# Six places of a two-layer decoder step moved between neighbouring stages, on one core

## What was changed

1. Pooling sums: GpSimd does the last group's sums (`pooled_sums(3)`) ahead of `sample(6)`, not behind it.
2. Last restore: VectorE restores the last third of x in two halves, the first ahead of the last eviction of stage 2, when TensorE has finished the first half of the last unit's matmuls.
3. Pooled evictions: ScalarE does the first six of the twelve ahead of the last chunk's deviation.
4. Row sums at the load: ScalarE squares each token-major tile with an accumulating output; the 72 sum matmuls go. Square root and reciprocal are taken on a column per tile, and nine transposes after the second unit of stage 2 spread it over the partitions, from where VectorE copies it.
5. Sample merge: own scores, merged transposes and sample values are each one unit later on TensorE.
6. First low part: that of the first 344 tokens is made in two halves, and the first unit starts after one.

```diff
@@ GpSimd, stage 2
             sample(5)
+            pooled_sums(3)
             sample(6)
-            pooled_sums(3)
             pooled_means(3)
@@ ScalarE, stage 1
-            for i, (n, h) in enumerate(HALVES):
-                act.wait_ge(sem("x_t"), tile_at(n, h))
-                act.copy(gxh[:, part(h, n), TILES0[n][0]], raw_tile(n, h))
-                if 2 <= n < NPT and h == 0:
-                    act.wait_ge(sem("x_ss"), n - 1)
-                sq = sqn if n == NPT else sqt[n % 2][:, part(h, n), :]
-                act.activation(sq, raw_tile(n, h), ACT.Square).then_inc(sem("x_s"), 1)
+            def high(n):
+                for h in range(2 if n < NPT else 1):
+                    act.wait_ge(sem("x_t"), tile_at(n, h))
+                    act.copy(gxh[:, part(h, n), TILES0[n][0]], raw_tile(n, h)).then_inc(sem("x_s"), 1)
+
+            def token_sums(n):
+                rows = TILES0[n][1]
+                act.wait_ge(sem(f"x_in{min(n, NPT - 1) // 2}"), 32 if n < NPT - 2 else 48)
+                if n >= 2:
+                    act.wait_ge(sem("x_ss"), n - 1)
+                act.activation(sqt[n % 2][0:rows, :], xin[:, n, :] if n < NPT else xsin, ACT.Square,
+                               accum_out=ssc[0:rows, n:n + 1]).then_inc(sem("x_ss"), 1)
+
+            for n in range(NPT - 2):
+                high(n)
+                token_sums(n)
+            token_sums(NPT - 2)
+            high(NPT - 2)
+            token_sums(NPT - 1)
+            token_sums(NPT)
+            high(NPT - 1)
+            high(NPT)
@@ ScalarE, stage 3
+            pooled_scaled(range(0, 6))
             deviation(NC - 1)
-            for j in range(4 * NB):
-                ...
+            pooled_scaled(range(6, 4 * NB))
@@ VectorE, stage 2
             for b, c in enumerate(COLS0):
-                dve.wait_ge(sem("norm_rms"), b + 1)
-                dve.reciprocal(rstd[:, c], rstd[:, c]).then_inc(sem("norm_rstd"), 1)
+                dve.wait_ge(sem("x_t"), 2 * NPT + 3)
+                dve.tensor_copy(rstd[:, c], sums0[:, c]).then_inc(sem("norm_rstd"), 1)
...
-                if v >= NB * (OUT0 - IN0) - NB:
+                if NB * (OUT0 - IN0) - NB <= v < NB * (OUT0 - IN0) - 1:
                     restore(dve, slice(0, KD), b)
+                if v == NB * (OUT0 - IN0) - 2:
+                    dve.wait_ge(sem("in0_half"), 1)
+                    restore(dve, slice(0, KD // 2), NB - 1)
+                if v == NB * (OUT0 - IN0) - 1:
+                    restore(dve, slice(KD // 2, KD), NB - 1)
@@ VectorE, output projection of layer 1
-            for b in range(NB - 1):
-                outputs_low(b)
+            outputs_low(0, slice(0, KD // 2))
+            outputs_low(0, slice(KD // 2, KD))
+            outputs_low(1)
...
+            evict1(0)
             dve.wait_ge(sem("self_mm"), 1)
             step(dve.tensor_copy(sself, bank[4][0:R, 0:1]))
-            evict1(0)
@@ TensorE, stage 1
-                if n >= 1:
-                    tile_sums(n - 1)
...
-            tile_sums(NPT - 1)
-            pe.wait_ge(sem("x_v"), V_VEC)
-            tile_sums(NPT)
@@ TensorE, stage 2
+                if v == 2:
+                    pe.wait_ge(sem("x_v"), 2 * NPT + 2 + len(COLS1))
+                    for n, (c, rows) in enumerate(TILES0):
+                        mm = pe.transpose(sums0[:, c], rsc[0:rows, n:n + 1].to_broadcast([rows, P]), ident[0:rows, 0:rows])
+                    mm.then_inc(sem("x_t"), 1)
@@ TensorE, stage 3
-            pooled(range(2, 6))
+            pooled(range(2, 8))
             head_transposes(NC - 1)
-            pooled(range(6, 9))
+            pooled(range(8, 9))
@@ TensorE, output projection of layer 1
-                if v == 1:
+                if v == 2:
                     own_scores()
-                if v == 7:
+                if v == 8:
                     merged_transposes()
-                if v == 8:
+                if v == 9:
                     sample_values()
```

More of the change, by code:

```diff
@@ L236, in build @@
         tn = carve(M[:, M_COLS - 3 * T:])
-        sqt = [tn(KD, P) for _ in range(2)]
-        sqn = tn(KD, NS)
+        sqt = [tn(D) for _ in range(2)]
+        ssc, rsc = (M[:, M_COLS - (j + 1) * (NPT + 1):M_COLS - j * (NPT + 1)] for j in range(2))
         gxh = GR[:, :].rearrange("p (k t) -> p k t", k=KD)
@@ L575, in build @@
         COLS0 = (slice(0, 512), slice(512, SEQ), slice(SEQ, T))
+        COLS1 = ((P, slice(0, 4)), (P, slice(4, NPT)), (NS, slice(NPT, NPT + 1)))
         def tile_at(n, h):
@@ L860, in _ @@
         def _(act):
-            for i, (n, h) in enumerate(HALVES):
-                act.wait_ge(sem("x_t"), tile_at(n, h))
-                act.copy(gxh[:, part(h, n), TILES0[n][0]], raw_tile(n, h))
-                if 2 <= n < NPT and h == 0:
-                    act.wait_ge(sem("x_ss"), n - 1)
-                sq = sqn if n == NPT else sqt[n % 2][:, part(h, n), :]
-                act.activation(sq, raw_tile(n, h), ACT.Square).then_inc(sem("x_s"), 1)
+            def high(n):
[6 more added lines that the diff above has]
+                if n >= 2:
+                    act.wait_ge(sem("x_ss"), n - 1)
+                act.activation(sqt[n % 2][0:rows, :], xin[:, n, :] if n < NPT else xsin, ACT.Square,
[9 more added lines that the diff above has]
+            high(NPT)
             phase_end(act, 1)
-            for b, c in enumerate(COLS0):
-                act.wait_ge(sem("x_ss"), (4, 8, 9)[b])
-                act.activation(rstd[:, c], sums0[:, c], ACT.Sqrt, bias=epsc[:, 0:1], scale=1.0 / D).then_inc(sem("norm_rms"), 1)
+            act.wait_ge(sem("x_ss"), NPT + 1)
+            for rows, c in COLS1:
+                act.activation(rsc[0:rows, c], ssc[0:rows, c], ACT.Sqrt, bias=epsc[0:rows, 0:1], scale=1.0 / D).then_inc(sem("norm_rms"), 1)
             act.dma_start(sprow, a["state_pool"].rearrange("b r c -> (b r) c")).then_inc(sem("pool_in"), 16)
@@ L1018, in _, with pooled_scaled @@
             raw(NC - 1, 1)
-            deviation(NC - 1)
-            for j in range(4 * NB):
[L1021 to L1024, removed]
+            def pooled_scaled(units):
+                for j in units:
+                    g, b = divmod(j, NB)
+                    act.wait_ge(sem("pm_mm"), j + 1)
+                    act.activation(ups[:, g, blk(b)], bank[1 + j % 2][:, 0:TB], ACT.Copy, scale=gain(VROW["pool_scale"] + g))\
+                       .then_inc(sem("pm_ev"), 1)
+            pooled_scaled(range(0, 6))
+            deviation(NC - 1)
+            pooled_scaled(range(6, 4 * NB))
             phase_end(act, 3)
@@ L1241, in _ @@
             phase_end(dve, 1)
+            for b, (rows, c) in enumerate(COLS1):
+                dve.wait_ge(sem("norm_rms"), b + 1)
+                dve.reciprocal(rsc[0:rows, c], rsc[0:rows, c]).then_inc(sem("x_v"), 1)
             dve.memset(onesc, 1.0).then_inc(sem("scan_const"), 1)
@@ L1702, in _, with outputs_low @@
                     result(n - 2)
-            def outputs_low(b):
+            def outputs_low(b, k=slice(0, KD)):
                 dve.wait_ge(sem("o_hi"), b + 1)
-                dve.tensor_tensor(ol[:, :, blk(b)], oT[:, :, blk(b)], oh[:, :, blk(b)].bitcast(F32), ALU.subtract)\
+                dve.tensor_tensor(ol[:, k, blk(b)], oT[:, k, blk(b)], oh[:, k, blk(b)].bitcast(F32), ALU.subtract)\
                    .then_inc(sem("o_lo"), 1)
@@ L1748, in _ @@
             evict1(7)
+            evict1(8)
             dve.wait_ge(sem("self_mm"), 3)
             dve.tensor_copy(oT[:, :, SEQ:T], bank[7][:, 0:HA * NS].rearrange("p (h b) -> p h b", h=HA)).then_inc(sem("self_in"), 1)
-            evict1(8)
             dve.wait_ge(sem("self_in"), 9)
@@ L1785, in _ @@
             pe.wait_ge(sem("cst_in"), 16)
[L1786 to L1791, removed]
             pe.wait_ge(sem("const"), 3)
@@ L1834, in _ @@
                                        start=(k == 0 and c == 0), stop=(k == KD - 1 and c == 2))
+                    if v == NB * (OUT0 - IN0) - 1 and k == KD // 2 - 1:
+                        mm.then_inc(sem("in0_half"), 1)
                 mm.then_inc(sem("dense_mm"), 1)
@@ L2291, in output_unit @@
                 if v < NB - 1 or v == (NB - 1) * KD:
-                    pe.wait_ge(sem("o_lo"), b + 1)
+                    pe.wait_ge(sem("o_lo"), 1 if v == 0 else b + 2)
                 if v >= DBANKS:
@@ L2297, in output_unit @@
                 for k in range(KD):
+                    if v == 0 and k == KD // 2:
+                        pe.wait_ge(sem("o_lo"), 2)
                     for c, (w_, r) in enumerate(((wh, oh), (wh, ol), (wl, oh))):
```

## The program it belongs to

```python
def trunk(x, ml_state, pool_buf, past, pos0, p):
    for layer in range(DEPTH):
        h = rmsnorm(x, p['norm_mix'][layer])
        if layer % 2 == 0:
            y, ml_new, buf_new = mlstm_pool_mixer(h, ml_state, pool_buf, pos0, p)
        else:
            y, ckv_new, kpe_new = mla_mixer(h, past, pos0, p)      # latent attention over a paged cache
        x = x + y
        x = x + sqrelu_mlp(rmsnorm(x, p['norm_ffn'][layer]), p['w_up'][layer], p['w_down'][layer])
    return rmsnorm(x, p['norm_final']), ml_new, buf_new, ckv_new, kpe_new

def mlstm_pool_mixer(h, ml_state, pool_buf, pos0, p):
    z = h @ p['w_in0']                     # q, k, v, output gate, pooling input u, gates
    ...
    hm, c, n, m = mlstm_scan(q, k, v, ig, lf, ...)                 # 4 heads, chunk by chunk
    hp, new_buf = pool_mix(u, pool_buf, pos0, p['pool_w'], p['pool_scale'])
    y = jnp.concatenate([hm.astype(h.dtype), hp], axis=-1) @ p['w_out0']
    return y, (c, n, m), new_buf

def pool_mix(u, buf, pos0, pool_w, pool_scale):                    # windows 2, 4, 8, 16
    ...
        pooled = wsum / cnt[None, :, None] - uf[..., sl]
        outs.append(jnp.einsum('btc,cd->btd', pooled, pool_w[g].astype(F32)))
    y = jnp.concatenate(outs, axis=-1) * pool_scale.astype(F32)
    ...
```

## The kernel as it stood

| what | value |
| --- | --- |
| time, median of three runs | 2675.53 us |
| the profiled execution | 2684.95 us, span 2682.8 us |
| busy PE / DVE / ACT / POOL | 2601.0 / 1104.6 / 588.2 / 809.5 us |
| chain that ended last | PE 89%, DVE 6%, the others 1% or less each |
| stage 1 ends | 34.4 us after the span's start |
| stage 2 ends | 291.5 us |
| stage 3 ends | 357.3 us |
| output projection of layer 1 starts | 1830.8 us |

### Its profile

One profiled execution on the slowest core, in us unless ns is written; L12 is line 12 of the kernel. 1 busy time (PEld: TensorE's weight loads), 2 busy tenths in 40 slices (PEclk: granted clock), 3 DMA queues, 4 the chain that ended last, 5 costly groups with the idle time before them and its releaser, 6 DMA issues.

```text
span 2682.8 us, 42285 instructions
## 1 busy us (share of the span) xinstructions
PE 2601.0 (97%) x16925; PEld 2433.3 (91%) x16925; DVE 1104.6 (41%) x2047; ACT 588.2 (22%) x1290; POOL 809.5 (30%) x432
## 2 busy tenths in 40 slices
PE   8999789999999999999999998998999999999998
PEld 8999756999999999999677777777999999999998
DVE  4447733422222222254546444556742222222224
ACT  3003521210111011131234334552211001100113
POOL 1006601433333333323000001334453333333330
PEclk9999899999999999999999999998999999999999
DMA  3124300211111111111000003872121111111101
GB/s 98 48 56 149 111 28 24 87 48 44 45 44 47 47 47 47 39 55 28 23 17 21 20 17 135 271 269 66 55 64 48 48 47 47 47 47 47 47 23 63
DMA packets 191168, 168.65 MB, mean 63 GB/s; under 512 B 16036, under 2 KB 180134, under 8 KB 186829
## 3 DMA queue, kind: packets, MB, share of 16 engines
q1 hardware_dynamic: 172926, 115.33, 14.7%
q0 software_dynamic: 7584, 41.98, 4.5%
q10 hardware_dynamic: 10551, 9.83, 1.1%
HBM read 157.97 MB, written 9.36 MB: 62 GB/s over the span
## 4 chain that ended last, share of the span: by engine, by line
PE 89%; DVE 6%; DMA 1%; PEld 1%; ACT 1%; POOL 1%; issue 1%; PEldq 0%; SPq 0%; ACTq 0%; DVEq 0%; POOLq 0%
PE psum L1993 27%; PE psum L2009 26%; PE psum L509 9%; PE psum L1833 7%; PE psum L2033 3%; PE psum L2209 3%; PE psum L2159 2%; PE psum L2299 2%; PE psum L2221 1%; PE psum L2149 1%; PE psum L2244 1%; PE psum L2136 1%; DVE Zr L432 1%; PE psum L2140 1%; PE psum L2139 1%
## 5 line engine op out<-in xcount | busy, mean ns | idle before, releaser
L1509 DVE TENSOR_TENSOR X<-psum,X 128x344 f32<-128x344 f32 x384 | 197.7, 516 | 472.6 <-PE psum L2009 472.6
L1993 PE MATMUL psum<-Gr,Mr 128*128 128x344 f32 x1536 | 366.7, 320 | 0.8 <-DVE Zr L432 0.8
L2009 PE MATMUL psum<-Zr 128*128 128x344 f32 x2304 | 365.9, 320 | 1.2 <-DVE X L1509 1.2
L2009 PE MATMUL psum<-Zr,Mr 128*128 128x344 f32 x2304 | 365.7, 320 | 0.0
L1993 PE MATMUL psum<-Gr,Zr 128*128 128x344 f32 x1536 | 365.4, 320 | 0.0
L2009 PEld LDWEIGHTS psum<-Zr 128*128 128x128 f32 x2304 | 363.4, 188 | 1.5 <-DVE X L1509 1.5
L2009 PEld LDWEIGHTS psum<-Zr,Mr 128*128 128x128 f32 x2304 | 363.5, 188 | 0.0
L1039 ACT ACTIVATE Zr<-M 128x344 fp32r<-128x344 f32 x192 | 94.4, 492 | 1180.1 <-DVE M L1497 1180.1
L782 POOL TENSOR_TENSOR Mr<-W,ones 128x1024 fp32r<-128x1024 f32 x72 | 138.0, 1916 | 577.9 <-PE psum L1993 200.1
L782 POOL TENSOR_TENSOR Zr<-W,ones 128x1024 fp32r<-128x1024 f32 x75 | 143.4, 1912 | 516.7 <-PE psum L2009 232.9
L1993 PEld LDWEIGHTS psum<-Gr,Mr 128*128 128x128 f32 x1536 | 266.0, 188 | 1.4 <-DVE Zr L432 1.1
(11 more groups left out here) (361 smaller groups left out, 3505.3 us busy)
## 6 DMA issues: line engine op xcount, KB each, us to landing
W<-in_w_up SPq DMA_DIRECT2D x64, 512.0 KB, 4.1
W<-in_w_down SPq DMA_DIRECT2D x64, 512.0 KB, 3.5
W<-in_w_in SPq DMA_DIRECT2D x26, 512.0 KB, 4.0
W<-in_w_out SPq DMA_DIRECT2D x20, 512.0 KB, 4.1
Z<-in_x_prompt SPq DMA_DIRECT2D x8, 512.0 KB, 7.0
M<-kq_scratch ACTq DMA_DIRECT2D x8, 512.0 KB, 4.8
out_y_p<-Z SPq DMA_DIRECT2D x8, 512.0 KB
M<-decay_scratch SPq DMA_DIRECT2D x6, 512.0 KB, 3.5
```

The costliest lines, as they stand in the source:

```text
L1509: dve.tensor_tensor(x[:, m, blk(b)], bank[v % DBANKS][:, 0:TB], x[:, m, blk(b)], ALU.add)\
L1993: mm = pe.matmul(bank[v % DBANKS][:, 0:TB], w[:, k, :], r[:, k, blk(b)], start=(k == 0 and c == 0), stop=(k == KD - 1 and c == 2))
L2009: mm = pe.matmul(bank[v % DBANKS][:, 0:TB], w[:, k, :], r[:, k, blk(b)], start=(k == 0 and c == 0), stop=(k == KH - 1 and c == 2))
```

## Measured

The edit hardly moved the run time (-0.36%).

The six moves made the kernel faster: 2668.45 us median (2667.64 to 2670.48, six runs) against 2681.39 us (2675.33 to 2682.72, six runs of the kernel before, three of them new), ratio 0.9964 with a 95% interval of 0.9949 to 0.9978. By the ratio that is 9.7 us of 2681.39; the medians differ by 12.9. The times of the kernel before lie in two groups, near 2676 and near 2682 us, and the profiled run of before (2684.95) lies above both; the two traces are 17.0 us apart, of which about 7 are not the change's. Of the 17.0, 8.0 had come up by the end of stage 3 and 4.6 came in the output projection of layer 1. Another 4.9 lie between the two, where nothing was changed: up to the page loop's last matmuls, the last work ahead of that projection, it took 1468.5 us before and 1463.6 after, and 1463.5 to 1468.5 in eight traces. Behind the projection the kernel after took 0.4 us longer.

What follows compares the result with a forecast made beforehand. TensorE was taken to bound the kernel (97% busy), with its idle time at stage ends to be won. Four stage ends, 7.5, 2.2, 3.3 and 0.3 us, sum to 13.3 us: predicted 2662 us, range 2656 to 2669.

Steps and rivals of the forecast that it cites:

- the end of stage 2: Input projection of layer 0: pooling sums fill GpSimd's wait, GpSimd done by about 276, last gate near 284; gain 7.5 us.
- TensorE's end of 279.9: Input projection of layer 0: TensorE's last unit was taken to end at 279.9 us, VectorE's evictions near 283.
- ScalarE's gate near 284: Input projection of layer 0: ScalarE's last gate was expected near 284 us, after evictions and halved last restore near 283.
- Stage 1: Input load: sum matmuls go, ScalarE at 2.3 us per tile; 4.4 us earlier, less 1.2 transposes and 1 clock; gain 2.2.
- The pooled evictions: End of stage 3: six of twelve evictions fit mostly ahead of the last deviation; gain 3.3 us.
- The output projection: Layer 1: first unit starts some 2 us earlier, but unit 7 still needs eviction 3 at 1863; gain 0.3 us.

## Afterwards

### Why the prediction was wrong: the end of stage 2, its largest step

- The stages: stage 1 loads and transposes the input, stage 2 is the input projection of layer 0 with the pooling sums beside it, stage 3 the mLSTM chunks and the pooled matmuls. The forecast was 2662 us, 13.3 us less than the 2675.53 of three runs; measured were 2668.45 us and, by the ratio 0.9964 (0.9949 to 0.9978), a gain of 9.7 us. The direction held and the time lay inside the range of 2656 to 2669, near its upper end. Part of that is luck: the 2675.53 are at the low end of what the kernel before takes, and from the 2681.39 us of all six of its runs the forecast time asks for 19.4 us, twice the gain that was measured.
- The main cause of what was measured is that TensorE's idle time at the ends of three stages shrank. One change at a time, the traces give 3.6 us for doing six pooled evictions earlier, 1.9 for taking the row sums at the load and 1.7 for the pooling sums with the halved restore, 7.2 together; the forecast had 13.0 for the three. The ratios say 0.15%, 0.08% and 0.07%, and 0.07% for the later sample merge with the halved low part, each give or take 0.1%: 0.37% together, against 0.36% for all six moves.
- The step that failed is the end of stage 2, put at 7.5 us. Moving the last pooling sums into GpSimd's wait and halving the last restore, alone, gave 1.7 us in the trace and 1.9 by the ratio (0.9993, 0.9982 to 1.0004). GpSimd did finish early, at 274.2 us in the kernel after, but the forecast held VectorE's times and TensorE's end of 279.9 fixed while work moved beside them. With these two changes alone, the eviction that ends VectorE's part came 5.1 us later than in a trace of the old order, by three things. The sums now run beside VectorE's work for a sample and for the last weight panel, whose first step takes 3.0 us and not 1.2: 3.0 us of delay reach the restores (with some chance in it, as traces of one code differ by up to 3.1 us over stage 2). The last unit of TensorE ended 247.3 us after stage 1, against 242.4 to 245.5 in the old order, and with three of the four levels of those sums cut to 16 columns (most of them left out) the step took 1.22 us and the unit ended 1.7 us sooner. The first restore then meets the pooling means and takes 5.2 us, not 3.3, of which the second, at 3.0 and not 4.3, gives most back: 0.6 us. And the first half of the last restore goes ahead of the last eviction, on which ScalarE's gate (2.2 us) and a table load (1.28) wait: 1.5 us. With the restore whole, stage 3 followed the eviction before the last by 7.5 us, with the halves by 9.0 in three traces.
- The hold of GpSimd on VectorE shows in single rows: VectorE operations on 128x8 that take 0.17 us took up to 1.84 us, the one of 1.84 beside a GpSimd sum of 1.92. The Trainium skill, in "SBUF — State Buffer", section "SBUF: two separate sides", says that a GpSimd operation that reads SBUF and a VectorE operation with two SBUF inputs contend for one port pair by an exclusive lock, and that the loser waits for the other's whole instruction. The trace agrees.
- The table load took 1.28 us. The Trainium skill, in "ScalarE: Activation LUTs", section "What ACT_TABLE_LOAD costs", gives about 1283 ns for the load itself, and the trace agrees. The forecast's end of stage 2, ScalarE's gate near 284, had no term for it. In the kernel before the load ran from 283.2 to 284.5 us, hidden behind GpSimd's work until 291.2; in the kernel after it ended at 285.9, and stage 3 began 0.1 us later.
- Stage 1 was put at 4.4 us earlier, less 2.2 for nine transposes and a slow start of stage 2. With this change alone it came out at 5.6 less 3.7: ratio 0.9992, 2.1 us, for a forecast of 2.2. That agreement is luck, as two sizes were off and cancelled. ScalarE needed 2.0 us a tile and not 2.3, and the slow start cost 2.7 us and not 1: TensorE idled 5.89 us, the granted clock went to 0.50 (1.2 GHz), and 48 matmuls took 10.31 us where 7.6 is the full clock's time. In the kernel after they took 9.78.
- The pooled evictions were put at 3.3 us and gave 3.6 in the traces (stage 3 in 62.8 and 63.3 us against a mean of 66.6) and 4.0 by the ratio 0.9985 (0.9972 to 0.9997). The reason held: six of twelve fit ahead of the last deviation.
- The output projection was put at 0.3 us, because its unit 7 (a unit is 24 matmuls) waits for the eviction at the end of the sample merge in either order. That fits what the full clock shows: 109.6 and 109.7 us in two traces of the old order, and 111.1 and 111.3 in the new, of which 1.5 went to a stretch of 4 us at a granted clock of 0.57 to 0.58. The 4.6 us between the traces of before and after are the clock's: in the profiled run of before unit 7 took 6.52 us at a mean granted clock of 0.55 (1.0 is 2.4 GHz, 0.50 is 1.2) and in that of after 4.03 at 1.00. Whether the new order protects the clock is left open. Moved alone it gave 0.9993 (0.9983 to 1.0002), and its ten runs lay within 4.7 us, where the ten runs of each kernel with a part of the change and the old order spread over 7 to 11 us.

### What to carry to other kernels

Work moved into an engine's idle time can slow what runs beside it on other engines: look at the rows of VectorE in the stretch that GpSimd's work moves to, and price them at the contended length. When the engine that ends a stage is relieved, follow the next chain to its last link, down to the table load, before taking the whole idle time as gain; and keep evictions that another engine waits for ahead of work that nobody waits for. Where TensorE loses the matmuls that filled a loading stage, count the slow start of the next one against the gain.

### What the hardware showed

- Thirty-one runs of one program, the kernel before, took from 2675.14 us at a mean granted clock of 0.992 to 2684.56 us at 0.989. Chance thus moves a time by more than any of the single moves did (0.15% at most), and the ratios alone could not price them. Single stages vary less: in traces with the same code for them, stage 3 took 65.8 to 67.2 us and began at 289.0 to 291.5.
- The clock's loss after a short idle time is not the same in each run: with the same code, TensorE waited 3.0 us before unit 7 and then ran its 24 matmuls in 3.96 us in one trace and in 6.52 in another.
- Stage 2 up to TensorE's last unit took 242.4 to 245.5 us in three traces with the same code in it, and the 1460 us and more between stage 3 and the output projection of layer 1 took 1463.5 to 1468.5 us in eight.
